# A gated convolution whose LayerNorm steps are paced by matmuls, with the mean's statistics from added pairs of channels

## The diff under test

The counter takes a weight. In the gated convolution a tile of products and a tile of the output projection count two, a tile of gates one, and the chain there begins at a count of five and takes a step every two. The two LayerNorm chains of that stage (`PAIRED`) form their mean's operand from added pairs of channels: four operations that each add chunk c, chunk c+4 and the two biases, in place of eight casts, and four matmuls in place of eight for the mean's statistics. The squares and their eight matmuls stay.

```diff
-    def unit(self):
-        self.left -= 1
+    def unit(self, weight=1):
+        self.left -= weight
         if self.left <= 0:
             next(self.steps, None)
             self.left = self.stride
...
+PAIRED = ((1, 1), (2, 0))
...
+        it.paired = (i, t) in [(i, 3 * h + x) for i, h in PAIRED for x in range(3)]
...
     def ln_stats(it):
...
-                pe.wait_ge(*at("zb", it.key, it.nch - 1))
+                pe.wait_ge(*at("zb", it.key, 3 if it.paired else it.nch - 1))
             pe.wait_ge(*claim(it.bm, ("ln", it.key, "A", it.nch - 1)))
-            mm_group(it.bm, n, it.nch, lambda c: it.ones[:, :], lambda c: it.zb[:, c, 0:n]) \
+            mm_group(it.bm, n, 4 if it.paired else it.nch, lambda c: it.ones[:, :], lambda c: it.zb[:, c, 0:n]) \
                 .then_inc(*done("stat", it.key, "m"))
...
     def cast(it, c):
...
+            if it.paired:
+                if c < 4:
+                    dve.wait_ge(*at(*ln_source(it, c + 4)))
+                    dve.scalar_tensor_tensor(out=it.zb[:, c, 0:it.n], in0=it.src(c), scalar=dcol("ccs", 7 * it.i + 3 + c), in1=it.src(c + 4),
+                                             op0=ALU.add, op1=ALU.add).then_inc(*done("zb", it.key, c))
+                return
...
     # out_proj and products of m1, on TensorE, ScalarE and VectorE:
-                    bg.unit()
+                    bg.unit(2)
...
     # the two chains of m1, on TensorE, ScalarE and VectorE:
-        bg.begin(ln_chain(main_chain(1, 1)), base=3)
+        bg.begin(ln_chain(main_chain(1, 1)), base=5, stride=2)
         m1(0)
-        bg.begin(ln_chain(main_chain(2, 0)), base=3)
+        bg.begin(ln_chain(main_chain(2, 0)), base=5, stride=2)
         m1(1)
```

More of the change, by code:

```diff
@@ L358, in __init__ @@
             self.i = 0
-            self.summed = False
+            self.summed = self.paired = False
         def add(self, c):
```

## What the kernel has to compute

```python
def layer_norm(x, g, b):
    x32 = x.astype(jnp.float32)
    mu = jnp.mean(x32, axis=-1, keepdims=True)
    var = jnp.mean(jnp.square(x32 - mu), axis=-1, keepdims=True)
    y = (x32 - mu) * lax.rsqrt(var + LN_EPS) * g.astype(jnp.float32) + b.astype(jnp.float32)
    return y.astype(x.dtype)

def mixer_c(x, w_in, b_in, conv_w, conv_b, w_out, b_out):
    h = x @ w_in + b_in                                   # (B, L, 3*D_C)
    bg, cg, v = jnp.split(h, 3, axis=-1)
    y = bg * dwconv(cg * v, conv_w, conv_b)
    return y @ w_out + b_out

def conv_glu(x, w_up, b_up, conv_w, conv_b, w_down, b_down):
    h = x @ w_up + b_up                                   # (B, L, 2*D_FF)
    g, v = jnp.split(h, 2, axis=-1)
    g = dwconv(g, conv_w, conv_b)
    return (jax.nn.silu(g) * v) @ w_down + b_down
...
    for i in range(DEPTH):
        ...
        h = layer_norm(DEEPNORM_ALPHA * h + m, mix_ln_g[i], mix_ln_b[i])
        f = conv_glu(h, ffn_w_up[i], ffn_b_up[i], ffn_conv_w[i], ffn_conv_b[i],
                     ffn_w_down[i], ffn_b_down[i])
        h = layer_norm(DEEPNORM_ALPHA * h + f, ffn_ln_g[i], ffn_ln_b[i])
```

## Where the time went without the edit

| | before |
|---|---|
| time, median of 3 runs | 1479.49 us (1478.18 to 1480.04) |
| profiled execution | 1475.26 us |
| its span on the slowest core | 1473.7 us |
| TensorE matmul busy | 1384.7 us (94%), 9666 matmuls |
| VectorE busy | 956.1 us (65%) |
| ScalarE busy | 781.1 us (53%) |
| mean granted TensorE clock, slowest core | 0.986 |

### Profiler output for the unedited kernel

How to read it: one execution, slowest core, us unless ns; L and a number is a source line. 1 busy time by engine, 2 the same in 40 slices (tenths; PEclk the granted TensorE clock), 3 DMA queues, 4 the chain that set the end, 5 groups by cost and what they waited for, 6 DMA issues and landing times.

```text
span 1473.7 us, 25459 instructions; the slowest of 8 cores (1466.9 to 1473.7 us)
## 1 busy us (share of the span) xinstructions
PE 1384.7 (94%) x9666; PEld 934.5 (63%) x9666; DVE 956.1 (65%) x1607; ACT 781.1 (53%) x1378; POOL 164.1 (11%) x284
## 2 busy tenths in 40 slices
PE   4999579999999999999899999999999999999996
PEld 2667346666666666666566666666666666666676
DVE  4555568687832587862378768758876237979656
ACT  1445565877720577850155345338786008676345
POOL 2000111111100111110001110111111001121100
PEclk9999899999999999999999999999999999999998
DMA  9464233744445344445424543534445454575423
GB/s 139 54 118 143 70 104 49 117 82 72 72 68 79 50 78 78 74 78 79 73 44 65 79 72 58 79 66 80 78 72 86 71 88 75 95 129 106 80 47 78
DMA packets 76964, 118.88 MB, mean 81 GB/s; under 512 B 5520, under 2 KB 40128, under 8 KB 76848
## 3 DMA queue, kind: packets, MB, share of 16 engines
q0 software_dynamic: 59696, 99.82, 42.7%
q1 hardware_dynamic: 17152, 17.44, 5.0%
HBM read 200.21 MB, written 8.39 MB: 142 GB/s over the span
## 4 chain that ended last, share of the span: by engine, by line
PE 72%; DVE 14%; ACT 5%; issue 4%; SPq 3%; DMA 2%; POOL 0%; DVEq 0%; ACTq 0%; POOLq 0%
PE ps L431 50%; PE ps L648 15%; DVE hr L1101 3%; SPq L1592 3%; PE ps L688 2%; DVE hr L1104 2%; DMA hb<-xT 2%; PE ps L554 1%; PE ps L494 1%; DVE arena L1325 1%; DVE cb L1336 1%; DVE cb L1398 1%; DVE arena L1391 1%; ACT cb L972 1%; DVE arena L1408 1%
## 5 line engine op out<-in xcount | busy, mean ns | idle before, releaser
L431 PE MATMUL ps<-hb,ringA 128*128 128x344 bf16 (+9 forms) x5952 | 878.7, 310 | 45.0 <-DMA hb<-xT 21.1
L431 PEld LDWEIGHTS ps<-hb,ringA 128*128 128x128 bf16 x5952 | 584.1, 98 | 334.7 <-issue 50.8
L781 ACT ACTIVATE hb<-hr,PT 128x344 bf16<-128x344 f32 (+6 forms) x144 | 96.4, 672 | 289.8 <-DVE hr L1104 289.7
L648 PE MATMUL ps<-arena,ringB 128*128 128x344 bf16 (+5 forms) x1584 | 231.5, 307 | 1.4 <-DVE hr L1349 0.9
L911 ACT ACTIVATE gb<-ps,PT 128x344 bf16<-128x344 f32 (+5 forms) x264 | 144.4, 547 | 165.9 <-PE ps L431 157.3
L648 PEld LDWEIGHTS ps<-arena,ringB 128*128 128x128 bf16 x1584 | 153.0, 97 | 78.9 <-issue 3.0
L1456 POOL DMA_DIRECT2D ringA<-wA x130 | 92.9, 715 | 756.2 <-PE ps L431 592.3
L1349 DVE SCALAR_TENSOR_TENSOR hr<-hr,DT,ps 128x344 f32<-128x344 f32 (+5 forms) x72 | 40.4, 568 | 152.1 <-PE ps L648 152.1
L1336 DVE SCALAR_TENSOR_TENSOR cb<-gb,PT,cb 128x1017 f32<-128x1017 bf16 (+3 forms) x60 | 77.1, 1285 | 75.3 <-ACT cb L914 75.3
L1325 DVE SCALAR_TENSOR_TENSOR arena<-ps,PT,cb 128x330 bf16<-128x330 f32 (+3 forms) x180 | 94.8, 568 | 47.4 <-PE ps L431 37.6
L914 ACT ACTIVATE cb<-ps,DT,PT 128x330 f32<-128x330 f32 (+3 forms) x180 | 114.0, 634 | 0.0
(11 more groups left out here) (141 smaller groups left out, 1244.3 us busy)
## 6 DMA issues: line engine op xcount, KB each, us to landing
ringA<-wA POOLq DMA_DIRECT2D x130, 512.0 KB, 6.5
ringB<-wB POOLq DMA_DIRECT2D x27, 704.0 KB, 8.1
hb<-xT POOLq DMA_DIRECT2D x6, 688.0 KB, 33.4
hr<-xT SPq DMA_DIRECT2D x2, 2064.0 KB, 8.8
hr<-xT POOLq DMA_DIRECT2D x3, 1376.0 KB, 15.5
outT<-hr SPq DMA_DIRECT2D x2, 1376.0 KB, 6.6
hb<-wB POOLq DMA_DIRECT2D x10, 256.0 KB, 9.0
hr<-hr SPq DMA_DIRECT2D x64, 32.2 KB, 2.9
```

Of the source, the lines that this page charges most:

```text
L431: mm = pe.matmul(ps[b][:, 0:n], lhs(k), rhs(k), start=(k == 0), stop=(k == nk - 1))
L648: mm = pe.matmul(ps[where[e]][:, 0:b - a], ringB[:, (B0[s, h] + oc) % RB, k, :], hid[:, k, a - lo:b - lo], start=(k == 0), stop=(k == NFC ...
L781: act.activation(out=hb[:, c, it.a:it.b], in_=it.src(c), func=AF.Identity, bias=pcol(bname, off + c), scale=pcol(gname, off + c)) \
```

## Timing with the edit

The kernel now needs 0.59% less time.

The changed kernel took 1469.61 us (median of 4, 1468.98 to 1471.56) against 1479.76 us (1478.18 to 1481.28) for the kernel before in the same comparison: 10.15 us less, a ratio of 0.9941 with a 95% interval of 0.9929 to 0.9953.

A forecast was written before the change was run, and what follows sets the result against it. TensorE sets the pace except where VectorE falls behind: 7.4 us of idle time plus 3.7 us of matmuls, at most 11.1 us, with 2 us of waits left. So 9 us less than 1479.5, about 1470.5 us, range 1467 to 1476.

The forecast's parts named there:

- 24 matmuls are 3.7 us off TensorE's path: Gated convolution's LayerNorm statistics: 96 matmuls become 72, taking 3.7 us off TensorE's path, at 14.9 us for 96.
- Of 7.4 us of idle time, 2 us stay, around the steps with pairs: Two stretches of products and gates: TensorE idles 7.4 us; 2 us of waits stay, VectorE being over 90% loaded there.
- The waits go because about nine of a chain's steps move out into the projection: Products and gates: about nine of some 40 steps per chain move into the output projection, lowering VectorE's load per stretch.
- Pairs save VectorE 1 us per tile: The two LayerNorm chains: four added pairs take 2.2 us where eight casts took 3.2 us, for six tiles.
- The way to a slower time: Output projection: moved steps put VectorE behind, TensorE idles some 5 us at each next stage's head; 1482 us, slower 0.06.

## Review

### Why the prediction was right

The forecast was 1470.5 us (1467 to 1476), and 1469.61 us was measured. The main cause is what it named: TensorE's waits for VectorE inside the gated convolution nearly all went, and so did 24 statistics matmuls. The convolution's length, from ScalarE's first read of a value product to the last residual of the output projection, fell from 243.0 to 233.2 us, and three steps account for it. The new pace alone, with the eight casts and all 96 statistics matmuls, took 239.6 us (3.4 us less). With the pairs on VectorE as well, but the 24 matmuls put back as redundant work, it took 236.7 us (2.9 us less). Without these matmuls it took 233.2 us (3.5 us less). In the first two steps together TensorE's waits for VectorE fell from 7.5 to 1.5 us; in the third they did not change (1.4 us).

That the whole time came within 0.9 us of the forecast is partly luck. The forecast's 9 us less were 5.4 us of waits and 3.7 us of matmuls; measured were 6.1 and 3.5 us. But the time of the kernel before, 1479.76 us in this comparison, was 1476.0 and 1477.1 us in two later ones, and in the two profiled executions the cores' spans are on average only 4.2 us apart, with longer stretches ahead of and behind the convolution that no run explains.

- *24 matmuls are 3.7 us off TensorE's path.* Right: 3.5 us.
- *Of 7.4 us of idle time, 2 us stay, around the steps with pairs.* The size was nearly right and the place was wrong. The waits fell by 6.1 us. In the changed kernel no wait for a product's read is left, around the steps with pairs or elsewhere; the 1.4 us left are the projection's first reads, which were 1.3 us before. Around two steps with pairs (791.8 to 800.0 us) VectorE was busy for 8.14 of 8.20 us, and TensorE for all 8.20. Products and gates use six PSUM banks in turn, so a short backlog need not stop TensorE; how long it may be was not measured.
- *The waits go because about nine of a chain's steps move out into the projection.* Needed, but not enough. (By the counter's code it is eight of 40, and among products and gates a step comes per 18 matmuls, not 16, because a gate's leftover count is dropped.) With the pairs kept, moving the steps without weighting units by their matmuls left the convolution at 236.5 us on the cores that kept the full clock; weighting without moving left it at 236.3 us; with neither of the two it took 237.3 us, with both 233.2 us. Each alone is worth about 1 us, the two together 4.1. With only one of them TensorE waits at another place: at the statistics bank of the next tile (3.4 us in four waits) when the steps stay ahead of the projection, at the projection's head (4.2 us in two waits) when a gate's 8 matmuls count as much as a product's 16. These two runs differ from the change in small further ways (the counter's remainder is kept; in the first some units carry two steps), so the split between them is a reading and not a clean cut.
- *Pairs save VectorE 1 us per tile.* Somewhat less: 0.9 us by the durations (3.2 to 2.3 us), 0.6 us by VectorE's busy time, in which operations overlap. And the sum gave it no time of its own. With the new pace and 96 statistics matmuls in both kernels, pairs in place of casts took the convolution from 239.6 to 236.7 us: 2.9 us. The pairs, which look like a saving on TensorE, are worth nearly as much through VectorE. Without the pairs the new pace gained 3.4 us in the convolution, not the 5.4 us that the forecast's waits amounted to.
- *The way to a slower time: VectorE falls behind in the projection, hb comes late, TensorE idles at the next stage's head.* It did not happen. TensorE was busy for 31.00 of 31.00 us of the first projection (829 to 860 us) with VectorE at 21.78 us, and no wait stands at the head of either next stage (850 to 880 us, 960 to 1010 us).

### What to carry to other kernels

When background work is dealt into an in-order engine by a counter, let the counter count what the bounding engine spends: in the kernel before, a unit of 8 matmuls (1.15 us of TensorE) that carried a whole step cost VectorE 1.39 us, or 1.99 us with two casts in the step, and no average over the stage shows that. Here such weights gained about 1 us while all steps stayed ahead of the projection, and 4.1 us with steps moved into it. Look also at the stretch behind: idle time of the helper engine in a stage's tail is room for steps, and a backlog that is only pushed on turns up at the next hand-over, so read TensorE's waits by place as well as in total. To split a change that saves work on two engines, put the work back on one of them alone; the length of the stage, from two named instructions, told kernels 1 us apart from each other where the whole time could not.

### What the hardware showed unexpectedly

In the kernel with steps moved into the projection but without the weights, every core had the same wait of 2.09 or 2.10 us at the head of the second projection. On three of the eight the granted clock fell behind it. From 940 to 960 us those cores show a mean clock of 0.91 and 112 or 113 matmuls, the others 1.00 and 123, all with 17.91 us of TensorE busy time, and their convolution is 1.6 us longer. The first and the second 4 us behind that wait, on a core that kept its clock (the wait ended at 945.48 us) and then on one that did not (948.46 us); stretch, length, engines, clock, DMA:

```profile
945.50:949.50 4.00, 4.00 (x28) 2.65 (x29) 4.00 (x10) 1.35 (x2) 0.00 (x0) 1.00 1.00 145
949.50:953.50 4.00, 4.00 (x29) 2.65 (x28) 2.70 (x6) 0.67 (x1) 0.25 (x1) 1.00 0.11 20
```

```profile
948.50:952.50 4.00, 4.00 (x17) 2.17 (x18) 3.05 (x7) 1.34 (x2) 0.00 (x0) 0.59 0.78 131
952.50:956.50 4.00, 4.00 (x29) 2.64 (x28) 2.82 (x6) 0.67 (x1) 0.00 (x0) 1.00 0.00 0
```

After the same idle time the second core ran for most of the first 4 us at the lower of the two levels (1.2 GHz) and issued 17 matmuls where the first issued 28; then it was back at the higher one (2.4 GHz). The equal wait at the head of the first projection, 2.10 or 2.11 us, left the clock at 1.00 on all eight cores, and so did the waits of the kernel before, 1.9 us at most, in the stretches of the convolution on its slowest core. What decides between the cores is not settled; a wait of about 2 us can cost 1.6 us more than its length.
